# The last FFN result in three column ranges instead of two: one half kept, the other cut in quarters

## The edit

The last item is laid out in three pieces instead of two, of 256, 128 and 128 columns (times two halves and two blocks), each with its own DMA and semaphore. The result is kept in three PSUM banks of these widths, for every one of the 11 items, so each block makes six matmuls instead of four. Gate, residual and store run once for each bank.

```diff
--- before.py
+++ after.py
@@ -74,7 +74,7 @@
     return bass.AP(ap.tensor, ap.offset + off, [list(ap.ap[0])] + dims)
 
 
-def layer(nc, xT, cols, shc, oneh, rel, off, gain, ada_e, ada_l, ada_p, wkv1, wkv2, wq, w1, wo, gu0, gu1, dn, dl,
+def layer(nc, xT, cols, shc, oneh, rel, off, gain, ada_e, ada_l, ada_p, wkv1, wkv2, wq, w1, wo, gu0, gu1, dn, dl0, dl1,
           wgl, w2, out):
 
 
@@ -218,7 +218,7 @@
         s_m = [sem(f"main{i}_in") for i in range(4)]
         s_ex = {k: [sem(f"ring{k}{i}_in") for i in range(n)] for k, n in (("e", 2), ("z", 4), ("c", 2), ("m", 3), ("n", 3), ("a", 2))}
         s_nin, s_bias = sem("near_in"), sem("bias_done")
-        s_out, s_last = sem("out_done"), sem("last_in")
+        s_out, s_last = sem("out_done"), [sem(f"last{i}_in") for i in range(2)]
         s_eps, s_init, s_silc, s_pre, s_gvd, s_bvp, s_bvs, s_sq, s_sqd, s_ssp, s_xstd, s_xrec, s_rsp, s_rsb = map(
             sem, "eps_set pool_init silc_done pre_done gv_done bv_x_psum bv_sbuf xsq xsq_added xss_psum xstd xrec xrs_psum xrs"
             .split())
@@ -268,7 +268,8 @@
         NSA_BANK, MOBA_BANK = ps[0], ps[1]
         O_BANK, KEX_BANK = MOBA_BANK, ps[5]
 
-        Y_BANK = [ps[0], ps[3]]
+        Y_BANK = [ps[0], ps[3], ps[4]]
+        Y_COLS = [(0, 256), (256, P), (256 + P, P)]
         ph_w = lambda w: PH_W[w // KD]
 
         def f_slot(f):
@@ -321,11 +322,10 @@
 
         def result(queue, a):
 
-            for c in range(2):
-                queue.wait_ge(s_yo, c + 1)
-                c_ = HALF * a + 256 * c
-                queue.dma_start(out[:, c_:c_ + 256], yo[64 * a:64 * a + 64, 1, 256 * c:256 * c + 256]
-                                ).then_inc(s_out, 16)
+            for b, (c, n) in enumerate(Y_COLS):
+                queue.wait_ge(s_yo, b + 1)
+                c_ = HALF * a + c
+                queue.dma_start(out[:, c_:c_ + n], yo[64 * a:64 * a + 64, 1, c:c + n]).then_inc(s_out, 16)
 
         @block.sync
         def _(sp):
@@ -410,13 +410,15 @@
                 if f < N_F - 1:
                     sp.dma_start(f_slot(f)[:, 0:f_width(f)], f_src(f)).then_inc(f_sem(f)[0], 16)
                 else:
-                    for i, s_ in enumerate((f_sem(f)[0], s_last)):
-                        sp.dma_start(f_slot(f)[:, D * i:D * i + D], dl[i]).then_inc(s_, 16)
+                    sp.dma_start(f_slot(f)[:, 0:D], dl0).then_inc(f_sem(f)[0], 16)
+                    for i in range(2):
+                        c = D + HALF * i
+                        sp.dma_start(f_slot(f)[:, c:c + HALF], dl1[i]).then_inc(s_last[i], 16)
 
             for f in range(N_F):
                 ffn(f)
             result(sp, 0)
-            sp.wait_ge(s_out, 64)
+            sp.wait_ge(s_out, 96)
 
         @block.gpsimd
         def _(pool):
@@ -1007,12 +1009,11 @@
                    ).then_inc(s_act, 1)
             mod_late(V_GTF, MISC)
             dve.wait_ge(s_modl, 5)
-            for c in range(2):
-                c_ = slice(256 * c, 256 * c + 256)
-                dve.wait_ge(s_y, c + 1)
-                TT(yo[:, 0, c_], Y_BANK[c][:, 0:256], modl(V_GTF)[:, c_], ALU.mult).then_inc(s_yg, 1)
-                dve.wait_ge(s_yg, c + 1)
-                TT(yo[:, 1, c_], yo[:, 0, c_], x1[:, c_], ALU.add).then_inc(s_yo, 1)
+            for b, (c, n) in enumerate(Y_COLS):
+                dve.wait_ge(s_y, b + 1)
+                TT(yo[:, 0, c:c + n], Y_BANK[b][:, 0:n], modl(V_GTF)[:, c:c + n], ALU.mult).then_inc(s_yg, 1)
+                dve.wait_ge(s_yg, b + 1)
+                TT(yo[:, 1, c:c + n], yo[:, 0, c:c + n], x1[:, c:c + n], ALU.add).then_inc(s_yo, 1)
 
         @block.tensor
         def _(pe):
@@ -1376,10 +1377,12 @@
                         pe.wait_ge(s_x1t, 1)
                         reduce_late(V_GTF, MISC)
 
-            def down(i, b, c):
+            def down(i, b):
+                c, n = Y_COLS[b]
                 for a in range(2):
-                    mm = MM(Y_BANK[b][64 * a:64 * a + 64, 0:256], actT[:, i, :],
-                            f_slot(N_GU + i // 2)[:, c + (HALF if i < N_HID - 2 else 256) * a:][:, 0:256],
+
+                    at = (D * (i % 2) + HALF * a + c if i < N_HID - 2 else 4 * c + 2 * n * (i % 2) + n * a)
+                    mm = MM(Y_BANK[b][64 * a:64 * a + 64, 0:n], actT[:, i, :], f_slot(N_GU + i // 2)[:, at:at + n],
                             start=(i == 0), stop=(i == N_HID - 1))
                 return mm
 
@@ -1389,17 +1392,17 @@
                     pe.wait_ge(*f_sem(f))
                 if i % 8 == 0:
                     pe.wait_ge(s_aTe, i // 8 + 1)
-                for b in range(2):
-                    mm = down(i, b, D * (i % 2) + 256 * b)
+                for b in range(3):
+                    mm = down(i, b)
                 if i == 7:
                     act_transposes(2)
                 if i % 2:
                     mm.then_inc(s_fu, 1)
 
-            for b in range(2):
-                pe.wait_ge(*((s_last, 16) if b else f_sem(N_F - 1)))
-                down(N_HID - 2, b, D * b)
-                down(N_HID - 1, b, D * b + HALF).then_inc(s_y, 1)
+            for b in range(3):
+                pe.wait_ge(*((s_last[b - 1], 16) if b else f_sem(N_F - 1)))
+                down(N_HID - 2, b)
+                down(N_HID - 1, b).then_inc(s_y, 1)
 
 
 def shape_constants(core):
@@ -1459,8 +1462,9 @@
     dn = a["w_down"][0].reshape(2, FBLK // P, P, D).transpose(1, 0, 2, 3).reshape(N_DN, 2, P, D)
     dn = dn.transpose(0, 2, 1, 3)
 
-    last = dn[-1:].reshape(1, P, 2, 2, 2, 256).transpose(0, 1, 4, 2, 3, 5)
-    dl = last.reshape(P, 2, D).transpose(1, 0, 2)
+    last = dn[-1].reshape(P, 2, 2, HALF)
+    piece = lambda c, n: last[:, :, :, c:c + n].reshape(P, 4 * n)
+    dl0, dl1 = piece(0, 256), np.stack([piece(256, P), piece(256 + P, P)])
     dn = dn[:-1].reshape(N_DN - 1, P, SLOT_W)
 
     ada = rows(a["w_ada"][0], 6 * D).reshape(P, KD, 6, D)
@@ -1492,7 +1496,7 @@
 
     shared = {k: np.ascontiguousarray(v) for k, v in dict(
         oneh=buckets_by_distance(), rel=rel, off=off, gain=gain, ada_e=ada_e, ada_l=ada_l, ada_p=ada_p, wkv1=wkv1, wkv2=wkv2, wq=wq, w1=w1, wo=wo, gu0=gu0, gu1=gu1,
-        dn=dn, dl=dl, wgl=wgl, w2=w2).items()}
+        dn=dn, dl0=dl0, dl1=dl1, wgl=wgl, w2=w2).items()}
     maps = []
     for core in range(NCORES):
         shc, valid = shape_constants(core)
```

## The computation

```python
x = x + gt_m[:, None] * (mix @ w_out[l])
h = rmsnorm(x, g_ffn[l]) * (1.0 + sc_f[:, None]) + sh_f[:, None]
gate, up = jnp.split(h @ w_gu[l], 2, axis=-1)
x = x + gt_f[:, None] * ((jax.nn.silu(gate) * up) @ w_down[l])
```

## Baseline

| what | before |
| --- | --- |
| median of 3 runs | 264.12 us (263.97 to 264.65) |
| the profiled execution, slowest core's time | 263.49 us |
| its span, first to last instruction (core 5) | 261.7 us |
| spans of the eight cores | 260.2 to 261.7 us |
| granted TensorE clock, mean | 0.997 to 1.000 |
| TensorE busy | 228.4 us (87%) |
| VectorE busy | 126.7 us (48%) |
| DMA, mean over the span | 320 GB/s |

### Its profile

One profiled execution on the slowest core, in us unless ns is written; L12 is line 12 of the kernel. 1 busy time (PEld: TensorE's weight loads), 2 busy tenths in 40 slices (PEclk: granted clock), 3 DMA queues, 4 the chain that ended last, 5 costly groups with the idle time before them and its releaser, 6 DMA issues.

```text
span 261.7 us, 3396 instructions; the slowest of 8 cores (260.2 to 261.7 us)
## 1 busy us (share of the span) xinstructions
PE 228.4 (87%) x1316; PEld 134.6 (51%) x1316; DVE 126.7 (48%) x224; ACT 91.1 (35%) x182; POOL 25.9 (10%) x42
## 2 busy tenths in 40 slices
PE   0569999989979999899999997998999999856664
PEld 0146777667845568565687654442333334333332
DVE  0536677757436895864674878513891000100002
ACT  1914223322832349696125754751300000000000
POOL 5004000003000653100000000000000000000000
PEclk9999999999999999999999999999999999999999
DMA  6999999999999999999999999999999999999971
GB/s 171 297 332 342 302 340 328 336 324 324 304 325 329 355 339 328 310 364 315 302 324 342 338 342 343 346 342 353 338 347 338 348 296 319 353 339 343 348 273 51
DMA packets 16307, 83.66 MB, mean 320 GB/s; under 512 B 2157, under 2 KB 2830, under 8 KB 8868
## 3 DMA queue, kind: packets, MB, share of 16 engines
q1 hardware_dynamic: 12552, 65.42, 75.6%
q0 software_dynamic: 3200, 17.63, 20.0%
q10 hardware_dynamic: 540, 0.40, 0.6%
HBM read 83.12 MB, written 0.33 MB: 319 GB/s over the span
## 4 chain that ended last, share of the span: by engine, by line
PE 60%; DMA 23%; DVE 7%; ACT 6%; issue 2%; ACTq 0%; SPq 0%; DVEq 0%
PE ps L1073 19%; PE ps L1370 13%; DMA ringn<-dn_dram 12%; DMA main<-ada_e_dram 9%; PE ps L1084 3%; PE ps L1237 3%; PE ps L1290 3%; PE ps L1028 3%; DMA par<-cols_dram 2%; PE ps L1148 2%; PE ps L1094 2%; DVE rsb L734 2%; PE ps L1157 2%; PE ps L1175 1%; PE ps L1186 1%
## 5 line engine op out<-in xcount | busy, mean ns | idle before, releaser
L1073 PE MATMUL ps<-whi,hhi 128*128 128x512 f32 x96 | 40.0, 417 | 1.2 <-ACT VB L620 1.2
L1073 PE MATMUL ps<-whi,hlo 128*128 128x512 f32 x96 | 37.7, 392 | 0.0
L1073 PE MATMUL ps<-wlo,hhi 128*128 128x512 f32 x96 | 37.5, 391 | 0.0
L502 ACT ACTIVATE whi<-wraw 128x512 fp32r<-128x512 f32 (+1 forms) x20 | 14.2, 712 | 28.8 <-PE ps L1073 19.7
L1073 PEld LDWEIGHTS ps<-whi,hhi 128*128 128x128 f32 x96 | 18.0, 188 | 11.9 <-issue 6.1
L764 DVE TENSOR_TENSOR wlo<-wraw,whi 128x512 fp32r<-128x512 f32 (+1 forms) x20 | 17.0, 851 | 13.9 <-ACT whi L502 13.9
L1073 PEld LDWEIGHTS ps<-whi,hlo 128*128 128x128 f32 x96 | 18.0, 188 | 4.2
L1073 PEld LDWEIGHTS ps<-wlo,hhi 128*128 128x128 f32 x96 | 18.1, 188 | 3.1
L782 DVE SCALAR_TENSOR_TENSOR acc_l<-ring_a,silc,acc_l 128x1024 f32<-128x1024 f32 x12 | 16.5, 1376 | 1.1 <-DMA ring_a<-ada_l_dram 0.6
L782 DVE SCALAR_TENSOR_TENSOR acc_l<-ringe,silc,acc_l 128x1024 f32<-128x1024 f32 x12 | 15.4, 1281 | 2.2 <-DMA ringe<-ada_p_dram 1.7
L1006 DVE TENSOR_TENSOR actn<-ps,sil 128x512 f32<-128x512 f32 (+1 forms) x3 | 1.9, 647 | 29.2 <-ACT sil L710 29.2
(11 more groups left out here) (202 smaller groups left out, 391.8 us busy)
## 6 DMA issues: line engine op xcount, KB each, us to landing
main<-ada_e_dram SPq DMA_DIRECT2D x8, 1024.0 KB, 21.5
ring_a<-ada_p_dram POOLq DMA_DIRECT2D x6, 1024.0 KB, 15.0
ringe<-ada_p_dram POOLq DMA_DIRECT2D x6, 1024.0 KB, 12.1
main<-wq_dram SPq DMA_DIRECT2D x4, 1024.0 KB, 28.0
main<-w_dram SPq DMA_DIRECT2D x4, 1024.0 KB, 15.7
main<-wo_dram SPq DMA_DIRECT2D x4, 1024.0 KB, 21.3
ringz<-gu_dram SPq DMA_DIRECT2D x4, 1024.0 KB, 27.6
main<-gu_dram SPq DMA_DIRECT2D x4, 1024.0 KB, 21.9
```

The lines of the kernel that those rows point to most:

```text
L502: nc.scalar.activation(split(0, w), raw_slot(w), ACT.Copy).then_inc(s_whi, 1)
L1073: mm = MM(bank[:, :], H[h][:, kk, P * t:P * t + P], split(p, w)[:, c0:c0 + 512], start=(kk == 0 and i == 0), stop=(kk == KD - 1 and i == 2))
```

## Timing with the edit

New time over old: 1.0056, so slower.

The changed kernel takes 266.20 us (median of 16 runs) against 264.53 us for the kernel before on the same chip: ratio 1.0056, 95% interval 1.0035 to 1.0076, so about 1.5 us slower. The ratios here leave out executions in which one die ran slower at a lower clock, one of the 16 here. The forecast was 264.5 us, no change. The profiled execution of the changed kernel took 267.19 us, with a longest span of 265.4 us.

What follows compares the result with a forecast made beforehand. The prediction took TensorE's wait for the second-last item's weights, then matmuls without a gap and VectorE's tail and stores, to bound the end. It summed 264.12 + 0.27 + 0.2 to about 264.5 us, range 263.9 to 265.1.

Steps and rivals of the forecast that it cites:

- the landing of the last weights ends no wait: Last item: TensorE runs without a gap from 254.42 us, so the landing of its finer weight transfers ends no wait.
- only what follows the first half's last VectorE operation counts: End of kernel: what counts follows 257.86 us, when the first half's add starts; the transfers keep their bytes.
- 24 records an item for 16: TensorE, each item: more matmul records at half the width; at half the pace they would cost nothing.
- Two more VectorE operations: VectorE's tail: two more fixed costs after TensorE is nearly through, end at 259.35 us, 0.27 us later.
- The third store: Each queue's third store goes at 259.35 us, no earlier than its data; a smaller last store may give back 0.1.
- 128-column matmuls: TensorE, last two items: at most 1.1 us more; the likeliest case takes a third, partly behind VectorE: 0.2 us.
- The 87 ns between records: Pace of 128-column matmuls with 64-column weights, 16 started in 1.3 us; adds at most 0.56 us an item.
- The way to a slower time that the forecast named: TensorE at the full 87 ns pace in the last two items, 1.1 us later: 265.0 us; chance of slower 0.16.

Runs made afterwards that it cites:

- with the transfer moved: Changed kernel with 120 wait instructions added early on TensorE's queue, so its eleventh instruction transfer comes earlier: 264.31 us, ratio 1.0028 against the kernel before.

## Looking back

### Why the prediction was wrong

The main cause that the runs show: the change added 44 matmuls to TensorE's program, and with them an eleventh 16 KB instruction transfer a few microseconds before the last weights land (ten before). With 140 idle instructions added to the kernel before, which bring that transfer near 251 to 253 us and change no matmul, load or store, the kernel became 0.46% slower (0.09 to 0.83%); with 70, which bring it only after TensorE has started on the second-last item of weights, it stayed equal (-0.12%, -0.35 to +0.10%). A second, smaller cause is the longer tail of two more VectorE operations and a third store, some 0.4 us (0.15%) by the traces. In the changed kernel the whole loss was 0.56% (0.35 to 0.76) in one measurement and 0.33% (0.00 to 0.66) in another; with the transfer moved some eight microseconds ahead it was 0.28% (0.08 to 0.49). So in the changed kernel itself the times alone do not resolve what the transfer costs; its packets show it on the two late cores, and the counts lean the same way: a core whose span lay more than 2.4 us above the median core of the kernel before stood in 4 of 11 executions, and in 1 of 12 with the transfer moved (5 and 4 for a line at 2.0 us).

The chain, as the profiled execution shows it on the slowest core: an instruction packet from 253.77 to 254.65 us on one DMA engine; right behind it, from 254.63 to 255.49, the last 8 KB packet of the second-last item, when all others had ended by 253.92; TensorE idle for 2.56 us before that item (at most 1.24 us before the change); the granted clock at 0.50 after it; and 1.68 us more than on other cores from there to the end of VectorE's work. The trace names no DMA engine: that both packets ran on one is read from their times, in this and in the two other late cores of the profiled executions.

Point by point:

- That the landing of the last weights ends no wait: right for the pieces of the last item. Those pieces alone, put into the kernel before, changed nothing (ratio 0.9996).
- That only what follows the first half's last VectorE operation counts: this step failed. It took the landing of the second-last item as given, since the transfers of weights kept their bytes. That wait stood in the row that the forecast began from, 1.22 us of idle time ended by a DMA, and what makes this landing later moves the end with it: it came after 2.56 us of idle time on the slowest core. The forecast counted 24 records an item for 16 only as time on TensorE, never as instructions that have to be fetched by DMA as well; it gave their fetch nothing, and alone it measured 0.46%, or 1.2 us.
- Two more VectorE operations, forecast at 0.27 us: measured 0.26 to 0.27 (4.60 us from the second-last item's start to VectorE's end before, 4.87 after). Right.
- The third store, forecast to cost nothing and perhaps to give back 0.1 us: it cost about 0.1 us (2.66 us from VectorE's end to the end of the span before, 2.77 after, means of eight cores). Wrong in sign, small.
- 128-column matmuls, forecast at 0.2 us and at most 1.1 us for the last two items: measured nothing, 1.96 us an item against 1.95. The 87 ns between records that the forecast took came from 16 records early in the kernel on core 5, 1.66 us long. On core 0 of the same execution the same 16 took 1.09 us, 55 ns apart. Timeline of that core of the kernel before:

```profile
22.16 1.09 PE L1062 MATMUL ps<-shp,xs 128*64 128x128 f32 x16
```

  On core 5 the first ten lasted 414 to 476 ns each and the last ones 272, and the trace's record of full clock begins there at 25.1 us, between them; on core 0 it begins at 20.4 us, before all 16. 421 ns is what 128-column records took at granted clock 0.50 on the changed kernel's core 2. So the 87 ns was very likely a rate taken in part at the half clock, where the last items run at the full one.
- The sum: the terms give 264.12 + 0.27 + 0.2 = 264.59 us; the stated 264.5 also needs the 0.1 us that the store did not give back.
- The way to a slower time that the forecast named, TensorE at the 87 ns pace and 265.0 us, was right in side and wrong in cause.

What stays open: with the transfer moved ahead, the changed kernel is still 0.28% slower, of which the tail explains about 0.15%; no run had the narrower matmuls without the tail. How often a core is caught was not the same from chip to chip. And in the first measurement cores that were not caught were late too, by up to 1 us, for no reason that a run shows.

### What to carry to other kernels

More instructions can cost without costing time on their engine: here they were loaded by DMA in 16 KB pieces, and one more piece can fall where the last data are awaited. When a change adds instructions to an engine, compare the instruction queue's count on the page and find in which window its last transfer falls, above all in a stage where DMA ends the waits. A late landing in the middle of such a stage was caught up here (a wait of 2.09 us at 247 us, and a span of 260.8); the same at the end is paid in full, and with it the half clock that can follow a long wait. And before a rate is taken from a row early in a kernel, compare that row on another core: the granted clock may have been another.

### What the runs showed of the hardware that was not expected

- An instruction transfer of 16 KB took about 0.9 us of one DMA engine (2.7% of 16 engines in 2 us) while weights were streaming. In other windows it was more: 4.5% in 2 us, 1.4 us. The 8 KB weight packet right behind it took 0.86, 0.86 and 0.82 us on the three late cores, where most took 0.31.
- After waits of 2.56, 2.40 and 2.26 us TensorE's next item ran at the half clock, granted 0.50: 3.32, 3.50 and 3.40 us instead of 1.95. After waits near 2.1 us it went either way: the clock fell after 2.09 us (changed kernel with the transfer moved, core 0, at 247 us), and did not after 2.11 us (same run, core 7, at 252 us).
- Matmul records of 128 columns with 64-column weights followed each other at half the interval of those of 256: 24 records lasted 1.96 us an item, 16 lasted 1.95.
- Redundant waits on a semaphore were packed two to an instruction; 140 such instructions early in the kernel did not show in the start of the down projection, at 226.3 us before and 226.4 with them (means of eight cores).
